# Turning the rows of a decoder layer a quarter at a time, inside the pieces of the first product

## The chip, the cores and the metric

The kernel runs on one core of one Trainium2 chip. The metric is device time in microseconds (us): the median over runs of the whole program. TensorE (PE) does the matrix products and the transposes; VectorE (DVE) and ScalarE (ACT) split operands, add and evict; GpSimd (POOL) computes the inverse root mean squares and issues some transfers; SyncE (SP) issues most of the transfers.

## The reference

One decoder layer on 256 tokens of width 2048, in float32:

```
x = x + 0.5 * post1(SwiGLU_1(pre1(x)))
u = pre_mix(x);  [MLA inputs | MoBA q,k,v] = u @ W_in
y = W_out(concat[RMSNorm(MLA heads), RMSNorm(MoBA heads)])
x = x + post_mix(y)
x = x + 0.5 * post2(SwiGLU_2(pre2(x)))
```

`pre`, `post` are RMSNorms with a gain. The SwiGLUs have width 5632, W_in has 3904 columns, and each of the two attentions has eight heads. The products run over the model width 2048, which is 16 chunks of 128.

## The kernel before

The 256 tokens are two tiles of 128 (`TILES`). Each float32 operand is split in two float32r parts, hi and lo, and each product takes three matmuls (`three_passes`): hi by hi, hi by lo, lo by hi. A weight comes in pieces of 128 x 2048 (four chunks of the contraction, 512 columns each): SP loads `raw`, ScalarE copies it to `w_hi` (`take_high`), VectorE subtracts to get `w_lo` (`take_low`), PE multiplies (`dense_piece`: 4 chunks x 2 tiles x 3 matmuls = 24). `w_hi` and `w_lo` have two slots, so `take_high` of a piece waits until the piece two before it is used.

Where the mixer and where the second FFN begin, the residual is added first, and the rows must be transposed before they can be the stationary operand. The 2048 columns of a row go in four quarters of four chunks. For quarter k: VectorE adds it for both tiles (`add` in `add_residual`, line 1525), PE turns it in eight transposes of 128 x 128 into a PSUM bank (`turn`, line 2110), ScalarE scales the turned chunks by the gain into `act_hi` (`turn_high`, line 854), VectorE makes `act_lo` (`turn_low`, line 1355), and PE uses it in piece k of the first block of weights (`first_block`, `dense_piece`). Each engine has its own queue, in the order of the program text; engines meet at semaphores: `rows_ready` (added), `quad_turned` (turned), `act_hi_ready`, `act_ready` (split), `hi_ready`, `lo_ready` (weights), `piece_used`. Quarters 0 and 2 are turned into banks 6 and 7, quarters 1 and 3 into banks 4 and 5, so that `turn` of quarter 2 or 3 waits for the split of the quarter two before.

VectorE's order at these places, before: add quarters 0 and 1; split quarter 0; `w_lo` of piece 1; add quarter 2; split quarter 1; add quarter 3; `w_lo` of piece 2; split quarter 2; `w_lo` of piece 3; split quarter 3. PE's: turn quarters 0 and 1, piece 0, turn quarter 2, piece 1, turn quarter 3, pieces 2 and 3. ScalarE's, in `mix_in` and in `gate_up`: act_hi of quarters 0 and 1, `w_hi` of piece 2, act_hi of quarter 2, `w_hi` of piece 3, act_hi of quarter 3, the squares of both row tiles (line 863, for the next norm), `w_hi` of piece 4. In the second FFN a sum on VectorE (`join_split`) stands between the split of quarter 3 and `w_lo` of piece 4, and behind the fourth quarter's additions POOL writes the rows to memory (line 827); SP's first loads of the paired operands (line 591) wait for that and for `rs` of the norm.

Of the kernel before, what the change touches and what calls it, by code (L numbers as in the profile page):

```python
# [39 lines left out]
BANK = 512  # L40
# [76 lines left out]
def fills_before(first):  # L117

    return first // RAW - (2 * (UNITS - 1) + DP // RAW) * (first >= IN)


def piece(first, i=0, step=0):


    return Piece(first + step * i, first % RAW, fills_before(first) + (step // RAW) * i, first % 2)
# [54 lines left out]
def build_layer(nc, x, xT_in, stream, paired, gains, post_gains, rope, out):  # L180
    ctx = ExitStack()
    with ctx:  # L182
# [188 lines left out]
        def cut(t, slot, chunks, width):  # L371

            return t[:, slot, 0:chunks * width].rearrange("p (c n) -> p c n", c=chunks)

        def result(block, t):

            return banks[:, 2 * (block % 2) + t, :]

        def tile_of(t):
            return slice(t * P, (t + 1) * P)  # L380

        def quarter(k):
            return slice(k * BANK, (k + 1) * BANK)
# [5 lines left out]
        def turn_at(turn, k, j):  # L389


            bank = ((0, 6, 4, 6) if turn == 2 else (6, 4, 6, 4))[k] + j // 2
            return banks[:, bank, (j % 2) * TOKENS:(j % 2 + 1) * TOKENS]

        def act_split(turn, c):


            if turn == 2 and c < DC // 2:
                return mix_hi[:, c, :], mix_lo[:, c, :]
            return act_hi[:, c, :], act_lo[:, c, :]  # L400

        def turned_chunk(turn, c):

            return xT[:, c, :] if turn == 0 else turn_at(turn, c // 4, c % 4)
# [154 lines left out]
        def rs_of(job, t=TILES - 1):  # L559

            return TILES * job + t + 1
# [779 lines left out]
        def _(dve):  # L1341
            def take_low(pc, width=PIECE):
                dve.wait_ge(hi_ready, pc.index + 1)
                nc.vector.tensor_tensor(w_lo[:, pc.split, 0:width], raw[:, pc.slot, 0:width],  # L1344
                                        w_hi[:, pc.split, 0:width], ALU.subtract).then_inc(lo_ready, 1)

            def turn_low(turn, k, chunks=range(4)):

                for j in chunks:
                    c = 4 * k + j  # L1350
                    if turn == 0 and k == 0:
                        dve.wait_ge(act_hi_ready, j + 1)
                    elif j % 2 == 0:
                        dve.wait_ge(act_hi_ready, DC * turn + c + 2)
                    nc.vector.scalar_tensor_tensor(  # L1355
                        out=act_split(turn, c)[1], in0=turned_chunk(turn, c),
                        scalar=gain[:, DC * turn + c:DC * turn + c + 1], in1=act_split(turn, c)[0], op0=ALU.mult, op1=ALU.subtract).then_inc(act_ready, 1)
# [157 lines left out]
            def add_residual(job, turn, scale_last, following=None):  # L1515

                def add(k, t):
                    if k == 0:  # L1520
                        scale_last(t)
                        dve.wait_ge(rows_landed[t], 16 * 2)
                        dve.wait_ge(rs_ready, rs_of(job, t))
                        dve.wait_ge(y_scaled, scaled_parts[job] - 1 + t)
                    nc.vector.scalar_tensor_tensor(
                        out=rows[:, t, quarter(k)], in0=scaled[:, t, quarter(k)], scalar=rs[:, job, t:t + 1],
                        in1=rows[:, t, quarter(k)], op0=ALU.mult, op1=ALU.add).then_inc(rows_ready, 1)

                for k in range(4):
                    for t in range(TILES):  # L1530
                        add(k, t)
                    if k >= 1:
                        if k == 3:
                            take_low(piece(following + 2))
                        turn_low(turn, k - 1)
                    if k == 1:
                        take_low(piece(following + 1))
                take_low(piece(following + 3))
                turn_low(turn, 3)

            scaled_parts = {R_POST1: 4, R_POST_MIX: 4 + 2 * OUT_BLOCKS}

# [533 lines left out]
            down_proj(GU1, DOWN1, 2, 1)  # L2076
            take_low(piece(IN))
            add_residual(R_POST1, 1, lambda t: scale_down(1, 4, t), IN)
            mix_in()
            latent_up()  # L2080
            attention()
            mix_out()
            add_residual(R_POST_MIX, 3, lambda t: scale_out(OUT_BLOCKS - 1, t), GU2)
            gate_up(GU2)
            down_proj(GU2, DOWN2, 26, 3)
# [4 lines left out]
        def _(pe):  # L2090
            def three_passes(out_ap, hi, lo, rhs_hi, rhs_lo, start, stop, chain=False):

                nc.tensor.matmul(out_ap, hi, rhs_hi, start=start, stop=False, skip_group_check=chain)  # L2093
                nc.tensor.matmul(out_ap, hi, rhs_lo, start=False, stop=False, skip_group_check=chain)  # L2094
                return nc.tensor.matmul(out_ap, lo, rhs_hi, start=False, stop=stop, skip_group_check=chain)  # L2095

            def turn(n_turn, k):

                source = heads if n_turn == 2 else rows
                if n_turn != 2 and k >= 2:  # L2100
                    pe.wait_ge(act_ready, DC * n_turn + 4 * (k - 1))
                if n_turn == 2 and k == 1:
                    pe.wait_ge(peaked, 2 * HEADS)
                if n_turn == 2 and k == 3:
                    pe.wait_ge(act_ready, DC * n_turn + 8)
                for t in range(TILES):
                    pe.wait_ge(rows_ready, 8 * (n_turn - 1) + 2 * k + t + 1)
                    for j in range(4):
                        c = 4 * k + j
                        mm = nc.tensor.transpose(turn_at(n_turn, k, j)[:, tile_of(t)],  # L2110
                                                 source[:, t, c * P:(c + 1) * P], ident[:, :])
                mm.then_inc(quad_turned, 1)

            def dense_piece(pc, i, blk, parity, width=BANK, n_turn=None):

                early = pc.index if isinstance(pc.index, int) and pc.index < 2 else None
                halves = isinstance(pc.index, int) and pc.index == IN + 8
                if halves:
                    pe.wait_ge(mix_lo_half, 1)
                elif early is None:  # L2120
                    pe.wait_ge(lo_ready, pc.index + 1)
                if i == 0 and not (isinstance(blk, int) and blk in (B_GU1, B_GU1 + 1)):
                    pe.wait_ge(taken, blk * 2 - 2)
                rhs_hi, rhs_lo = cut(w_hi, pc.split, 4, width), cut(w_lo, pc.split, 4, width)
                for j in range(4):
                    c = 4 * i + j
                    if halves and j == 2:
                        pe.wait_ge(lo_ready, pc.index + 1)
                    if early == 0 and j < 3:
                        pe.wait_ge(chunk_lo_ready, j + 1)  # L2130
                    elif early == 0:
                        pe.wait_ge(lo_ready, 1)
                    elif early == 1 and j == 0:
                        pe.wait_ge(chunk_lo_ready, 4)
                    elif early == 1 and j == 2:
                        pe.wait_ge(lo_ready, 2)
                    if n_turn is not None:
                        pe.wait_ge(act_ready, DC * n_turn + c + 1)
                    for t in range(TILES):
                        mm = three_passes(result(parity, t)[:, 0:width], act_hi[:, c, tile_of(t)],  # L2140
                                          act_lo[:, c, tile_of(t)], rhs_hi[:, j, :], rhs_lo[:, j, :],
                                          start=(c == 0), stop=(c == DC - 1))
                mm.then_inc(piece_used, 1)

            def first_block(at, blk, n_turn):

                if n_turn:
                    turn(n_turn, 0)
                    turn(n_turn, 1)
                dense_piece(piece(at), 0, blk, 0, BANK, n_turn)  # L2150
                if n_turn:
                    turn(n_turn, 2)
                dense_piece(piece(at + 1), 1, blk, 0, BANK, n_turn)
                if n_turn:
                    turn(n_turn, 3)
                dense_piece(piece(at + 2), 2, blk, 0, BANK, n_turn)
                dense_piece(piece(at + 3), 3, blk, 0, BANK, n_turn)

            def plain_product(stage, v, k):

# [495 lines left out]
```

## Time and profile before

| | |
|---|---|
| time, median of 3 runs | 1759.45 us (1759.31 to 1759.82) |
| span of the profiled execution | 1756.5 us |
| time of the profiled execution beyond its span | not listed; the median lies 2.9 us above the span |
| PE busy | 1737.1 us (99%) |
| VectorE, ScalarE, POOL busy | 1410.7, 1001.8, 65.3 us |
| mean granted clock of PE | 0.998 |

A busy share is over the whole span. A timeline row gives the start and the length in us, engine, line, operation, what is written from what is read, how many instructions are merged, and in brackets the engine's idle time before it with what ended it. A matmul's length reaches past the start of the next: they are pipelined, and the step from start to start is the shorter time.

### The profile page before, as it was taken

What the parts mean: (1) busy time and instruction counts of PE and PEld (TensorE: products, weight loads), DVE (VectorE), ACT (ScalarE), POOL (GpSimd) and SP (SyncE); (2) the same over time, 40 slices, a digit from 0 to 9 for tenths busy, and PEclk for the clock granted to TensorE, in tenths of its full rate; (3) what the DMA queues carried; (4) which work ended last, traced back from release to release, by engine and by line L of the source; (5) the groups of instructions that cost most, each with busy time, mean ns of one, the idle gap of its engine ahead of it and who ended that gap; (6) DMA issues with size and microseconds to landing.
All of it is one profiled execution on the core that took longest, in us unless ns stands there. A gap on an engine that the chain in (4) does not pass through costs nothing. (4 is left out here: it accounts for less than half of the span.)

```text
span 1756.5 us, 21394 instructions
## 1 busy us (share of the span) xinstructions
PE 1737.1 (99%) x7968; PEld 1442.3 (82%) x7968; DVE 1410.7 (80%) x1284; ACT 1001.8 (57%) x979; POOL 65.3 (4%) x99
## 2 busy tenths in 40 slices
PE   9999999999999999999999999999999999999998
PEld 8788888888888888788888878788888888888886
DVE  7888888888888888765578558888888888888887
ACT  6666565555655654543347446555666666555563
POOL 1000000000000000010000000000000000000000
PEclk9999999999999999999999999999999999999999
DMA  9777777777766554355441546777777777666453
GB/s 386 237 257 259 256 256 239 239 239 248 245 234 222 184 215 176 147 219 189 174 162 54 187 171 260 263 240 241 249 249 241 239 246 251 254 232 238 174 191 114
DMA packets 58978, 389.75 MB, mean 222 GB/s; under 512 B 6432, under 2 KB 6688, under 8 KB 16160
## 3 DMA queue, kind: packets, MB, share of 16 engines
q1 hardware_dynamic: 52720, 344.77, 50.1%
q0 software_dynamic: 6048, 44.04, 13.2%
q8 instruction: 44, 0.72, 0.2%
q14 instruction: 22, 0.18, 0.0%
q10 hardware_dynamic: 144, 0.04, 0.0%
HBM read 384.63 MB, written 4.19 MB: 221 GB/s over the span
## 5 line engine op out<-in xcount | busy, mean ns | idle before, releaser
L2093 PE MATMUL banks<-w_hi,act_hi 128*128 128x512 f32 (+1 forms) x1088 | 424.7, 390 | 1.1 <-DVE act_lo L1355 1.1
L2095 PE MATMUL banks<-w_hi,act_lo 128*128 128x512 f32 (+1 forms) x1088 | 421.5, 387 | 0.0
L2094 PE MATMUL banks<-w_lo,act_hi 128*128 128x512 f32 (+1 forms) x1088 | 421.2, 387 | 0.0
L1385 DVE TENSOR_TENSOR op_lo<-quads,op_hi 128x2048 fp32r<-128x2048 f32 x140 | 318.5, 2288 | 43.2 <-ACT op_hi L918 42.8
L918 ACT ACTIVATE op_hi<-quads 128x2048 fp32r<-128x2048 f32 x140 | 266.8, 1919 | 53.3 <-PE banks L2095 21.1
L2287 PE MATMUL banks<-w_hi,hid_split 128*128 128x512 f32 x992 | 275.1, 389 | 0.5 <-DVE hid_split L1616 0.5
L1374 DVE TENSOR_TENSOR w_lo<-raw,w_hi 128x2048 fp32r<-128x2048 f32 x80 | 181.3, 2287 | 78.3 <-ACT w_hi L892 78.3
L1344 DVE TENSOR_TENSOR w_lo<-raw,w_hi 128x2048 fp32r<-128x2048 f32 (+3 forms) x67 | 143.8, 2147 | 121.6 <-ACT w_hi L843 121.6
L2093 PEld LDWEIGHTS banks<-w_hi,act_hi 128*128 128x128 f32 x1088 | 204.6, 188 | 42.1 <-issue 1.8
L2095 PEld LDWEIGHTS banks<-w_hi,act_lo 128*128 128x128 f32 x1088 | 204.4, 188 | 41.7
L2094 PEld LDWEIGHTS banks<-w_lo,act_hi 128*128 128x128 f32 x1088 | 204.6, 188 | 40.0
L892 ACT ACTIVATE w_hi<-raw 128x2048 fp32r<-128x2048 f32 x80 | 153.2, 1914 | 130.2 <-DMA raw<-in_weights 81.1
L843 ACT ACTIVATE w_hi<-raw 128x2048 fp32r<-128x2048 f32 (+3 forms) x67 | 120.6, 1800 | 186.7 <-PE banks L2095 181.6
L1039 ACT ACTIVATE w_hi<-raw 128x2048 fp32r<-128x2048 f32 x63 | 120.8, 1918 | 173.3 <-PE banks L2287 173.3
L2287 PEld LDWEIGHTS banks<-w_hi,hid_split 128*128 128x128 f32 x992 | 185.9, 188 | 40.6 <-DVE hid_split L1616 1.3
L1610 DVE TENSOR_TENSOR w_lo<-raw,w_hi 128x2048 fp32r<-128x2048 f32 x63 | 144.3, 2291 | 60.9 <-ACT w_hi L1039 60.8
L2287 PE MATMUL banks<-w_lo,hid_split 128*128 128x512 f32 x496 | 152.7, 389 | 0.0
L2093 PE MATMUL banks<-op_hi,pair_hi 128*128 128x512 f32 x320 | 126.9, 397 | 0.9 <-DVE op_lo L1385 0.7
L2095 PE MATMUL banks<-op_hi,pair_lo 128*128 128x512 f32 x320 | 124.8, 390 | 0.0
L2094 PE MATMUL banks<-op_lo,pair_hi 128*128 128x512 f32 x320 | 124.6, 389 | 0.0
L2287 PEld LDWEIGHTS banks<-w_lo,hid_split 128*128 128x128 f32 x496 | 93.1, 188 | 19.3
L1627 DVE TENSOR_TENSOR op_split<-raw,op_split 128x1536 fp32r<-128x1536 f32 x56 | 98.1, 1751 | 0.0
(209 smaller groups left out, 2329.8 us busy)
## 6 DMA issues: line engine op xcount, KB each, us to landing
raw<-in_weights SPq DMA_DIRECT2D x203, 1024.0 KB, 5.1
quads<-in_paired SPq DMA_DIRECT2D x80, 1024.0 KB, 10.7
quads<-in_paired POOLq DMA_DIRECT2D x40, 1024.0 KB, 8.5
raw<-in_paired SPq DMA_DIRECT2D x32, 768.0 KB, 5.9
rows<-in_x SPq DMA_DIRECT2D x4, 1024.0 KB, 10.9
raw<-in_weights SPq DMA_DIRECT2D x6, 512.0 KB, 3.5
gain_row<-in_post_gains SPq DMA_DIRECT2D x3, 1024.0 KB, 6.6
raw<-in_weights SPq DMA_DIRECT2D x4, 768.0 KB, 4.1
```

Source lines behind the costliest of these rows:

```text
L843: nc.scalar.activation(w_hi[:, pc.split, 0:width], raw[:, pc.slot, 0:width], ACT.Copy)\
L892: nc.scalar.activation(w_hi[:, turn, :], plain_raw(v, k), ACT.Copy).then_inc(hi_ready, 1)
L918: nc.scalar.activation(op_hi[OP_SLOT[op]][:, :], op_raw(op), ACT.Copy)\
L1039: nc.scalar.activation(w_hi[:, pc.split, :], raw[:, pc.slot, :], ACT.Copy).then_inc(hi_ready, 1)
L1344: nc.vector.tensor_tensor(w_lo[:, pc.split, 0:width], raw[:, pc.slot, 0:width], w_hi[:, pc.split, 0:width], ALU.subtract).then_inc(lo_read ...
L1374: nc.vector.tensor_tensor(w_lo[:, turn, :], plain_raw(v, k), w_hi[:, turn, :], ALU.subtract)\
L1385: nc.vector.tensor_tensor(op_lo[:, slot, :], op_raw(op), op_hi[slot][:, :], ALU.subtract)\
L1610: nc.vector.tensor_tensor(w_lo[:, pc.split, :], raw[:, pc.slot, :], w_hi[:, pc.split, :], ALU.subtract).then_inc(lo_ready, 1)
L2093: nc.tensor.matmul(out_ap, hi, rhs_hi, start=start, stop=False, skip_group_check=chain)
L2094: nc.tensor.matmul(out_ap, hi, rhs_lo, start=False, stop=False, skip_group_check=chain)
L2095: return nc.tensor.matmul(out_ap, lo, rhs_hi, start=False, stop=stop, skip_group_check=chain)
L2287: mm = nc.tensor.matmul(banks[:, b + k, :], lhs, rhs[:, j, quarter(k)], start=n % HALF == 0 and j == 0 and lhs is hi and rhs is rhs_hi, st ...
```

## The change

VectorE: the four quarters are added and split one after the other (add quarter k, `w_lo` of piece k, split quarter k), where before quarter k + 1 was added ahead of the split of quarter k. PE: only quarter 0 is turned ahead of the first piece; quarter i + 1 is turned in the middle of piece i, ahead of its third chunk. ScalarE's, POOL's and SP's text is the same. Both places change (`n_turn` is 1 and 3; in the first FFN it is 0 and the rows come turned from memory).

```
     for k in range(4):
         for t in range(TILES):
             add(k, t)
-        if k >= 1:
-            if k == 3:
-                take_low(piece(following + 2))
-            turn_low(turn, k - 1)
-        if k == 1:
-            take_low(piece(following + 1))
-    take_low(piece(following + 3))
-    turn_low(turn, 3)
+        if k:
+            take_low(piece(following + k))
+        turn_low(turn, k)

 dense_piece:
     for j in range(4):
         c = 4 * i + j
+        if n_turn and i < 3 and j == 2:
+            turn(n_turn, i + 1)

 first_block:
     if n_turn:
         turn(n_turn, 0)
-        turn(n_turn, 1)
-    dense_piece(piece(at), 0, blk, 0, BANK, n_turn)
-    if n_turn:
-        turn(n_turn, 2)
-    dense_piece(piece(at + 1), 1, blk, 0, BANK, n_turn)
-    if n_turn:
-        turn(n_turn, 3)
-    dense_piece(piece(at + 2), 2, blk, 0, BANK, n_turn)
-    dense_piece(piece(at + 3), 3, blk, 0, BANK, n_turn)
+    for i in range(4):
+        dense_piece(piece(at + i), i, blk, 0, BANK, n_turn)
```

## Rows read from the trace of the kernel before

**Rows 1.** The page's first part: busy us, share of the span, instructions.
```profile
PE 1737.1 (99%) x7968; PEld 1442.3 (82%) x7968; DVE 1410.7 (80%) x1284; ACT 1001.8 (57%) x979; POOL 65.3 (4%) x99
```

**Rows 2.** Waits of PE: releaser, us in total, times, longest us.
```profile
PE banks L2110 <- DVE rows L1525: 4.7, 4, 1.7
```

**Rows 3.** Timeline of PE where the mixer begins (start us, us, ...).
```profile
707.73 0.66 PE L2110 MATMUL banks<-ident,rows 128*128 128x128 f32 x4 [0.97 <-DVE rows L1525]
...
710.10 1.98 PE L2110 MATMUL banks<-ident,rows 128*128 128x128 f32 x12 [1.72 <-DVE rows L1525]
...
712.29 0.47 PE L2093 MATMUL banks<-w_hi,act_hi 128*128 128x512 f32 x1 [0.21 <-DVE act_lo L1355]
...
717.84 1.03 PE L2110 MATMUL banks<-ident,rows 128*128 128x128 f32 x8
...
718.63 0.48 PE L2093 MATMUL banks<-w_hi,act_hi 128*128 128x512 f32 x1
```

**Rows 4.** Timeline of VectorE and ScalarE at the same place.
```profile
709.29 2.08 DVE L1525 SCALAR_TENSOR_TENSOR rows<-scaled,rs,rows 128x512 f32<-128x512 f32 x3
...
710.79 3.03 ACT L854 ACTIVATE act_hi<-banks,gain 128x256 fp32r<-128x256 f32 x8 [1.09 <-PE banks L2110]
...
711.66 1.66 DVE L1355 SCALAR_TENSOR_TENSOR act_lo<-banks,gain,act_hi 128x256 fp32r<-128x256 f32 x4 [0.30 <-ACT act_hi L854]
...
715.44 1.41 DVE L1525 SCALAR_TENSOR_TENSOR rows<-scaled,rs,rows 128x512 f32<-128x512 f32 x2
```

**Rows 5.** Timeline of VectorE and ScalarE where the second FFN begins.
```profile
1047.92 1.66 DVE L1355 SCALAR_TENSOR_TENSOR act_lo<-banks,gain,act_hi 128x256 fp32r<-128x256 f32 x4 [0.45 <-ACT act_hi L854]
...
1063.23 1.55 ACT L854 ACTIVATE act_hi<-banks,gain 128x256 fp32r<-128x256 f32 x4
...
1068.61 1.91 ACT L843 ACTIVATE w_hi<-raw 128x2048 fp32r<-128x2048 f32 x1
...
1070.55 2.29 DVE L1344 TENSOR_TENSOR w_lo<-raw,w_hi 128x2048 fp32r<-128x2048 f32 x1 [1.13 <-ACT w_hi L843]
```

**Rows 6.** Timeline of PE where the second FFN begins.
```profile
1044.14 0.66 PE L2110 MATMUL banks<-ident,rows 128*128 128x128 f32 x4 [0.56 <-DVE rows L1525]
...
1046.20 2.63 PE L2110 MATMUL banks<-ident,rows 128*128 128x128 f32 x12 [1.41 <-DVE rows L1525]
...
1048.55 0.77 PE L2093 MATMUL banks<-w_hi,act_hi 128*128 128x512 f32 x1
...
1054.80 1.04 PE L2110 MATMUL banks<-ident,rows 128*128 128x128 f32 x8
...
1061.15 1.03 PE L2110 MATMUL banks<-ident,rows 128*128 128x128 f32 x8
...
1072.92 0.48 PE L2093 MATMUL banks<-w_hi,act_hi 128*128 128x512 f32 x1
```

**Rows 7.** Timeline of ScalarE and VectorE ahead of the mixer's piece 4.
```profile
726.27 1.55 ACT L854 ACTIVATE act_hi<-banks,gain 128x256 fp32r<-128x256 f32 x4
...
731.65 1.26 ACT L843 ACTIVATE w_hi<-raw 128x1280 fp32r<-128x1280 f32 x1
...
732.94 1.49 DVE L1344 TENSOR_TENSOR w_lo<-raw,w_hi 128x1280 fp32r<-128x1280 f32 x1 [2.68 <-ACT w_hi L843]
```

**Rows 8.** Timeline of POOL and SP, second FFN.
```profile
1056.30 1.18 POOL L827 DMA_DIRECT2D out_rows<-rows  x2 [11.00 <-DVE rows L1525]
...
1070.13 14.05 SPq L591 DMA_DIRECT2D quads<-in_paired  x4
```

**Rows 9.** DMA issues there: from, engine, count, KB each, us to landing.
```profile
out_rows<-rows POOLq DMA_DIRECT2D x2, 1024.0 KB, 5.9
```

**Rows 10.** Windows: us; PE, PEld, DVE, ACT, POOL busy; PEclk; DMA; GB/s.
```profile
706.75:712.29 5.54, 2.63 (x17) 1.70 (x17) 4.71 (x8) 4.41 (x8) 0.81 (x2) 1.00 0.30 113
...
1043.58:1046.80 3.22, 1.26 (x9) 0.84 (x8) 2.60 (x5) 2.49 (x3) 0.81 (x2) 0.96 0.89 326
1046.80:1050.20 3.40, 3.40 (x13) 2.93 (x13) 2.95 (x7) 2.90 (x8) 0.00 (x0) 0.53 0.00 0
```

## The prediction

> **What bounds the kernel now.** The page's first part comes first: TensorE (PE) is busy for 1737.1 us of a 1756.5 us span [rows 1]. So little waiting is left, and a change is worth what it takes from PE's waits, less what it adds to PE's own stream. PE's waits, summed by releaser, say where they are: the transposes at the head of the mixer and of the second FFN waited 4.7 us in four waits for the added rows [rows 2], more than any other line. That is the most which a better order at these two places could win.
>
> Next the timeline of PE at the mixer's start [rows 3]. After the last product of the down projection PE idles 0.97 us, does four transposes (first tile of quarter 0), idles 1.72 us, does twelve (second tile of quarter 0, then all of quarter 1), waits 0.21 us and starts the first product at 712.29. Which wait ends last is read from the other engines [rows 4]. VectorE finishes both tiles of quarter 1 in the same run of three additions (709.29 + 2.08 = 711.37) and then itself waits 0.30 us for ScalarE's act_hi; ScalarE starts at 710.79, just when PE has turned quarter 0 (710.10 + 0.66). So the chain that sets 712.29 is: rows of quarter 0, second tile; four transposes; two act_hi; one act_lo; product. The additions of quarter 1 and its eight transposes (to 712.08) stand beside this chain, in time in which VectorE and PE would have waited. The second FFN shows the same chain: act_lo waits 0.45 us for ScalarE at 1047.92 [rows 5], and the first product comes at 1048.55 [rows 6].
>
> **The change, part by part.** I count from the first product (d = 0). The piece from 712.29 to 717.84 is 24 products in 5.55 us, the two pieces after the last turn take (1072.92 - 1061.15 - 0.79) / 2 = 5.5 us each [rows 3, 6]; a turn between pieces costs 0.79 us from its first transpose to the next product (717.84 to 718.63) [rows 3].
>
> *The first start (quarter 1 no longer ahead).* VectorE is free 1.3 us earlier, but act_lo can't start before act_hi, and act_hi not before quarter 0 is turned; neither moves. d stays (712.29 and 1048.55). Gain 0; at most the 1.33 us by which the additions move, at each place, if VectorE were the bound (a rival below); a loss has no cause here, since nothing is put before quarter 0.
>
> *Turn 1 goes from ahead of piece 0 into its middle.* Ahead, it was free. In the middle of the piece it stands between products that have nothing to wait for: +0.8 us at each place. Lower bound 0 (if the transposes overlapped the products about them, which the 0.79 us of rows 3 contradicts), upper 1.03, the whole span of a turn [rows 3]. I take 0.8. Turns 2 and 3 move from between pieces into pieces 1 and 2 at the same price: nothing for PE directly. Sum for PE: 1.6 us.
>
> *Additions and splits, VectorE's and ScalarE's order.* VectorE's steps are: two additions 1.4, one w_lo 2.3, four act_lo 1.65 [rows 4, 5]. In the new order quarter 1 is added by d + 2.35 and wanted by turn 1 at d + 2.75; behind that turn the second half of piece 0 is queued on PE, and w_lo of piece 1 (done d + 4.6) doesn't depend on it. Its act_lo begins at d + 4.7, the first is there by d + 5.2, wanted at d + 6.3. Piece 2's w_hi waits for the end of piece 0 as before; its w_lo ends by d + 10.8, the act_lo's first by d + 11.5, wanted at 12.6. Quarter 3 is added by d + 14.0 and wanted at d + 15.35; its first act_lo is ready at d + 17.7, wanted at 18.9. So no quarter is late, the tightest margin is 0.4 us: cost 0, at most a few tenths for turn 1.
>
> *The stall behind, which the later turn 3 makes.* ScalarE's program order puts the two row squares and then w_hi of piece 4 behind act_hi of quarter 3. In the second FFN, from the start of that act_hi (1063.23) to the end of w_lo (1070.55 + 2.29 = 1072.84) is 9.61 us, and PE takes up piece 4 at 1072.92 [rows 5, 6]: already no slack. Before, turn 3 stood two whole pieces ahead of piece 4; after, only one and a half. From the start of turn 3, w_lo is there after 1.06 (the turn and ScalarE's start) + 9.61 = 10.7 us, PE arrives after 0.79 + 2.75 + 5.5 = 9.04 us: PE waits 1.6 us. In the mixer piece 4 is narrower and the same stretch is 8.16 us (726.27 to 732.94 + 1.49) [rows 7]: 1.06 + 8.16 - 9.04 = 0.2 us. Bounds: 0 if VectorE and ScalarE catch up by means that I don't see, 2.1 and 0.5 us if their queues are half a microsecond later. I take 1.6 + 0.2.
>
> *The spill of rows.* POOL writes the rows out once quarter 3 is added: its issue moves from 1056.30 to about 1048.55 + 14.0 = 1062.6, and lands some 1.2 + 5.9 us later, by 1070 [rows 8, 9]. SP's loads of the operands are queued behind it and behind rs, which now lets them go at 1070.13 [rows 8]. rs comes from the squares, which start with ScalarE's chain 1.7 us later (1048.55 + 15.35 + 1.06 against 1063.23), at about 1071.8. So the spill still lands ahead of rs: cost 0; if it were late, the operands would be, by as much, and they have the time of PE's own stall above.
>
> *The clock.* In the second FFN PE did 1.26 us of work in the 3.2 us before 1046.8, all transposes, and the granted clock is 0.53 in the next 3.4 us, that is 1.2 GHz instead of 2.4 [rows 10]. The first piece there takes 1054.80 - 1048.55 = 6.25 us against 5.55 in the mixer [rows 3, 6]: the dip cost 0.7 us, as about half of it lay under the gap. The mixer's gap is longer (5.54 us) but has 2.63 us of transposes in it, and the clock stayed 1.00 [rows 10]. The change takes 1.3 us of transposes out of the end of each gap (the last eight), leaving 1.3 us in 5.5: that looks like the second FFN before, so I expect a dip in the mixer too. A dip of the same 3.4 us costs 1.7 us if it lies wholly under products, 0.7 if placed as in the second FFN, 0 if it doesn't come; twice the dip costs 3.4. I take 1.5 for the mixer and 0.4 more than now for the second FFN (there from -0.7 to +1.7).
>
> One rule of the Trainium skill speaks against this step. The Trainium skill, "TensorE: Matmul & The Clock Gate", section "Part 4: PE-mode transpose", says that transposes don't count as PE being busy in the way that matmuls do. By that rule removing eight of them from the gap changes nothing for the clock, and the sum would be without the 1.9 us. The mixer before speaks against it: 5.54 us with nothing but transposes on PE, and no dip.
>
> **Sum.** 1.6 (turns) + 1.8 (stalls) + 1.9 (clock) = +5.3 us. The rows are of one execution with a span of 1756.5 us; the median of the runs is 1759.45, so some 2.9 us lie outside the span, or the profiled one was a little quicker; neither touches the sum. 1759.45 + 5.3 = 1764.8 us, its own range 1763.8 to 1766.2.
>
> **Rivals.**
>
> *The clock doesn't change* (the rule above as a mechanism: transposes carry nothing, or the dip falls in the gap). Then +3.4 us: 1762.9; with the present dip gone too 1762.2. For it: where the dip lies against the gap is chance. Against: 1.00 in the mixer and 0.53 in the second FFN with the fuller and the emptier gap. Chance 0.20.
>
> *The clock stays low longer*, since the products that come late don't lift it at once: another 1.7 us at one or both places: 1766.5 to 1768.2. For it: in the second FFN the dip spanned eight busy transposes, which now are gone. Chance 0.12.
>
> *Not slower: the first product comes earlier.* If VectorE's additions of quarter 1, not ScalarE, hold act_lo, d moves 1.33 us forward twice, -2.7, and the shorter gap spares the 1.9 of the clock: +0.7, 1760.2. It decides if the first two act_hi are there by 710.1; the row has the first of them start at 710.79. Chance 0.08.
>
> *The stalls don't add up*: PE's waits further on (here and there 0.3 to 0.7 us) absorb part, or ScalarE gets to piece 4 in time: -1.8, 1763.0. For it: after a stall the loads are further ahead. Against: [rows 6] no slack, and the whole of ScalarE's chain moves. Chance 0.08.
>
> **How the numbers follow.** The forecast has 0.52. Under 0.2% (3.5 us, about what a measurement of this kernel can tell from no change) counts as the same, so from 1763.0 on it is slower. The first rival's 0.20 lies 0.09 below that and 0.11 above, the third's 0.08 half in same and half in faster, the fourth's 0.08 as 0.03 and 0.05. Faster: 0.04. Same: 0.09 + 0.04 + 0.03 = 0.16. Slower: 0.80. The range is 1762.0 to 1767.4: it takes in the first rival and most of the second.
>
> **What would show it.** PE's timeline after: the first product as far behind the last down product as now (5.5 us in the mixer); eight transposes in the middle of pieces 0, 1 and 2, each 0.8 us to the next product; a wait of about 1.6 us of PE for w_lo at piece 4 of the second FFN and 0.2 in the mixer; the wait for rows still 4.7 us; a granted clock near half in the mixer's first 3.4 us. The forecast is wrong if d moves forward, if w_lo of piece 4 comes in time, or if the clock is at 1.00 at both starts.

## The result, and the profile after

The changed kernel takes 1766.22 us (median of six runs, 1764.70 to 1766.53) against 1759.38 us (1759.05 to 1759.82): 6.8 us more, a ratio of 1.0037 with a 95% interval of 1.0025 to 1.0048. On another occasion it was 1766.02 against 1759.40, 1.0039 (1.0025 to 1.0052). Slower was forecast, 1764.8 us in a range of 1762.0 to 1767.4. The sum of 5.3 us was 1.5 us short, and the narrower range beside it, to 1766.2 us, ends where the measured time lies.

The page of the profile after hardly shows it: PE is busy for 2.6 us more, with the same share as in [rows 1].

```profile
PE 1739.7 (99%) x7968; PEld 1443.7 (82%) x7968; DVE 1411.6 (80%) x1284; ACT 1001.7 (57%) x979; POOL 67.2 (4%) x99
```

PE's waits after (releaser, us in total, times, longest us) show two that have grown, for act_lo and for w_lo. The wait for rows is still 4.7 us [rows 2]; nothing of it was won.

```profile
PE banks L2105 <- DVE rows L1525: 4.7, 4, 1.7
PE banks L2088 <- DVE act_lo L1355: 4.2, 3, 1.5
PE banks L2088 <- DVE w_lo L1344: 1.8, 2, 1.5
```

The last two before:

```profile
PE banks L2093 <- DVE act_lo L1355: 1.1, 2, 0.9
PE banks L2093 <- DVE w_lo L1344: 0.3, 1, 0.3
```

The 0.3 us for w_lo that stood there before lies between the mixer's products and the second FFN (760 to 1040 us), in both kernels. So what is new for w_lo is one wait of 1.5 us, at piece 4 of the second FFN. Of the 4.2 us for act_lo, 1.2 lie in the first FFN, whose text didn't change.

The timeline of PE where the mixer begins, after (to be read beside [rows 3]), with the last product of piece 3 and the first of piece 4 at its end:

```profile
708.39 0.66 PE L2105 MATMUL banks<-ident,rows 128*128 128x128 f32 x4 [0.98 <-DVE rows L1525]
...
710.76 0.66 PE L2105 MATMUL banks<-ident,rows 128*128 128x128 f32 x4 [1.72 <-DVE rows L1525]
...
712.96 0.77 PE L2088 MATMUL banks<-w_hi,act_hi 128*128 128x512 f32 x1 [1.54 <-DVE act_lo L1355]
...
718.22 1.16 PE L2105 MATMUL banks<-ident,rows 128*128 128x128 f32 x8
...
719.13 0.48 PE L2088 MATMUL banks<-w_hi,act_hi 128*128 128x512 f32 x1
...
724.72 1.03 PE L2105 MATMUL banks<-ident,rows 128*128 128x128 f32 x8
...
739.91 0.39 PE L2090 MATMUL banks<-w_hi,act_lo 128*128 128x512 f32 x1
740.38 0.41 PE L2088 MATMUL banks<-w_hi,act_hi 128*128 128x320 f32 x1
```

From the first turn to the first product it is 4.57 us, as before (4.56). The eight transposes that filled the end of this gap are gone from it, and PE waits 1.54 us for act_lo instead of 0.21. Then twelve products take 5.26 us (712.96 to 718.22); after turn 1, twenty-four take 5.59. Piece 4 starts 0.47 us after the product before it, where the usual step is 0.23: 0.24 us late, too little for the list of waits. The same in the second FFN (beside [rows 6]), with PE's wait at piece 4 as the last line. There the step to piece 4 is 1.94 us (from 1078.91), which is 1.71 us late.

```profile
1048.73 0.66 PE L2105 MATMUL banks<-ident,rows 128*128 128x128 f32 x4 [0.56 <-DVE rows L1525]
...
1050.79 0.66 PE L2105 MATMUL banks<-ident,rows 128*128 128x128 f32 x4 [1.40 <-DVE rows L1525]
...
1052.98 0.77 PE L2088 MATMUL banks<-w_hi,act_hi 128*128 128x512 f32 x1 [1.54 <-DVE act_lo L1355]
...
1057.39 1.03 PE L2105 MATMUL banks<-ident,rows 128*128 128x128 f32 x8
...
1058.18 0.48 PE L2088 MATMUL banks<-w_hi,act_hi 128*128 128x512 f32 x1
...
1078.91 0.39 PE L2090 MATMUL banks<-w_hi,act_lo 128*128 128x512 f32 x1
1080.85 0.50 PE L2088 MATMUL banks<-w_hi,act_hi 128*128 128x512 f32 x1 [1.55 <-DVE w_lo L1344]
```

VectorE and ScalarE at the mixer's first quarter, then at piece 4 of the second FFN (beside [rows 4, 5]). VectorE has added quarter 0 by 710.71 and then idles 1.62 us until act_hi: the additions that were taken out of this place had been free there. At piece 4, w_hi starts only when the squares are done (the second runs from 1074.65 to 1076.56), and w_lo is there at 1080.79.

```profile
709.96 0.75 DVE L1525 SCALAR_TENSOR_TENSOR rows<-scaled,rs,rows 128x512 f32<-128x512 f32 x1
...
711.46 1.57 ACT L854 ACTIVATE act_hi<-banks,gain 128x256 fp32r<-128x256 f32 x4 [1.09 <-PE banks L2105]
...
712.33 1.66 DVE L1355 SCALAR_TENSOR_TENSOR act_lo<-banks,gain,act_hi 128x256 fp32r<-128x256 f32 x4 [1.62 <-ACT act_hi L854]
...
1076.57 1.90 ACT L843 ACTIVATE w_hi<-raw 128x2048 fp32r<-128x2048 f32 x1
...
1078.50 2.29 DVE L1344 TENSOR_TENSOR w_lo<-raw,w_hi 128x2048 fp32r<-128x2048 f32 x1 [2.61 <-ACT w_hi L843]
```

Windows after, the same columns as [rows 10] (the seventh is the granted clock): the first twelve products at both places, and the gap ahead of the mixer's with the microseconds in which its clock fell and rose again. The clock is at its lower level, 1.2 GHz, under all twelve in the mixer and for most of their time in the second FFN. In the mixer it had fallen between 711 and 712, a good microsecond ahead of the first product, and rose between 718 and 719.

```profile
712.96:718.22 5.26, 5.26 (x12) 4.00 (x13) 4.55 (x6) 0.07 (x1) 0.00 (x0) 0.50 0.00 0
1052.98:1057.39 4.41, 4.41 (x12) 3.48 (x13) 4.41 (x6) 0.07 (x1) 0.00 (x0) 0.61 0.00 0
709.00:712.90 3.90, 0.70 (x5) 0.42 (x4) 2.14 (x4) 2.81 (x5) 0.55 (x1) 0.84 0.12 49
711.00:712.00 1.00, 0.42 (x4) 0.18 (x2) 0.00 (x0) 0.54 (x2) 0.00 (x0) 0.81 0.00 0
718.00:719.00 1.00, 1.00 (x8) 0.80 (x8) 0.00 (x0) 0.00 (x0) 0.00 (x0) 0.77 0.29 118
```

In the two profiled executions the account is as follows. The turns in mid-piece cost 0.91 + 0.79 = 1.7 us. Piece 4 comes 1.71 + 0.24 = 1.95 us late. The twelve products at the lower clock take 5.26 - 2.75 = 2.5 us more in the mixer and 4.41 - 2.75 = 1.7 in the second FFN, less the 0.7 that the dip cost there before: 3.5 us. The first product of the second FFN comes 0.16 us earlier: 4.25 us after the first turn (1048.73 to 1052.98), where it was 4.41 before, with the clock down under the last transposes ([rows 6, 10]). Together 7.0 us.

Counted directly, from the first transpose to the first product of piece 4, the two stretches took 28.23 and 28.78 us before (to 735.96 and 1072.92) and take 31.99 and 32.12 us after (to 740.38 and 1080.85): 7.1 us more. The spans differ by 8.4 us (1764.9 and 1756.5). The other 1.3 us lie in code that is the same in both kernels, 0.66 us of it before the mixer (the last products of the down projection start at 706.80, against 706.14). The profiled execution after took 1766.53 us, 1.6 more than its span. If the same lies around the span before, that execution was at 1758.1, quicker than the six timed runs in this comparison (from 1759.05).

### The profile page after: what moved, and what is told of

The parts are those of the page before. It is cut to its first block and busy times, and to the rows that moved or that the text cites. A ratio compares the mean times of both kernels' runs of the same rounds, so it can differ in the third digit from the quotient of the medians.

```text
span 1764.9 us, 21394 instructions
## 1 busy us (share of the span) xinstructions
PE 1739.7 (99%) x7968; PEld 1443.7 (82%) x7968; DVE 1411.6 (80%) x1284; ACT 1001.7 (57%) x979; POOL 67.2 (4%) x99
```

## The experiments

All ratios are to the kernel before, whose medians on these occasions were 1758.62 to 1759.40 us.

**Quarter 1 ahead again.** VectorE adds quarters 0 and 1 first, PE turns both ahead of piece 0, quarters 2 and 3 stay in mid-piece.

```
-                    if n_turn and i < 3 and j == 2:
+                    if n_turn and 0 < i < 3 and j == 2:
                         turn(n_turn, i + 1)
...
                     turn(n_turn, 0)
+                    turn(n_turn, 1)
```

> The changed kernel, but quarter 1 is added and turned ahead of piece 0 again (quarters 2 and 3 stay in mid-piece). My theory (1.6 us for turn 1, 1.8 us for the stall at piece 4, some 3 us for the clock): the turn's cost and most of the clock's go, the stall stays: 1.9 us above the kernel before, about 1761.3, PE waiting 1.5 us for w_lo of piece 4 in the second FFN, and no dip of the clock in the mixer. Rival A (the dips are chance and have nothing to do with the transposes in the gap): the turns' 1.6 us go, 1764.6. Rival B (the loss is made by turning quarters 2 and 3 in mid-piece): 1766.2.

Measured: 1761.07 us, ratio 1.0013 (1.0004 to 1.0022), 2.4 us above the kernel before. Two thirds of the loss is gone. In the mixer the clock under piece 0 is 1.00; PE's wait at piece 4 is as in the changed kernel. The two stretches from the first transpose to piece 4 take 1.95 us more than before, which is what piece 4's lateness alone came to above. Rivals A and B fall. The windows of piece 0 in the mixer and in the second FFN, and PE's timeline at piece 4:

```profile
712.36:717.90 5.54, 5.54 (x25) 4.59 (x26) 5.54 (x10) 1.53 (x5) 0.00 (x0) 1.00 0.17 64
1049.35:1055.00 5.65, 5.65 (x24) 4.69 (x24) 5.65 (x10) 1.64 (x5) 0.00 (x0) 0.93 0.17 36
```

```profile
1075.12 0.50 PE L2092 MATMUL banks<-w_hi,act_hi 128*128 128x512 f32 x1 [1.52 <-DVE w_lo L1344]
```

**Unread transposes where turn 1 stood.** They write the banks that turn 1 will write later, and nobody reads what they write.

```
                     turn(n_turn, 0)
+                    for n in range(8):
+                        nc.tensor.transpose(turn_at(n_turn, 1, n % 4)[:, tile_of(n // 4)],
+                                            rows[:, n // 4, (n % 4) * P:(n % 4 + 1) * P], ident[:, :])
```

> The changed kernel, with eight transposes of quarter 0 that nothing reads, where turn 1 stood (behind turn 0, ahead of piece 0). My theory: the clock behaves as in the kernel before, so about 3 us below the changed kernel, 1763 (before + 1.6 turns + 1.9 stall). Rival A (chance): unchanged, 1766.2, the granted clock near 0.5 under piece 0 in the mixer.

Measured: 1761.17 us, ratio 1.0015 (1.0006 to 1.0024), 2.5 us above the kernel before, some 4 less than the changed kernel. That is a microsecond better than expected; the dip that the second FFN had before is gone here too. Work with no use, put in a wait, made the program shorter. The timeline of PE: the fills end inside the gap, and PE still waits 0.67 us for act_lo, so the first product isn't held; the windows of the first twelve products show the clock at 1.00 at both places. Rival A falls. This separates the clock from all else, since the real turn 1 is still in mid-piece. What it doesn't separate is whether the amount of work in the gap counts or the shorter wait at its end (0.67 us instead of 1.54). Turn 1 comes 2.82 us behind the first product here, as the prediction had it, and doesn't wait for rows.

```profile
709.85 0.66 PE L2105 MATMUL banks<-ident,rows 128*128 128x128 f32 x4 [1.72 <-DVE rows L1525]
710.35 1.04 PE L2147 MATMUL banks<-ident,rows 128*128 128x128 f32 x8
712.05 0.47 PE L2088 MATMUL banks<-w_hi,act_hi 128*128 128x512 f32 x1 [0.67 <-DVE act_lo L1355]
...
714.87 1.04 PE L2105 MATMUL banks<-ident,rows 128*128 128x128 f32 x8
```

```profile
712.05:714.87 2.82, 2.82 (x13) 2.28 (x14) 2.82 (x6) 0.07 (x1) 0.00 (x0) 1.00 0.00 0
...
1049.40:1052.20 2.80, 2.77 (x12) 2.31 (x13) 2.80 (x6) 0.09 (x1) 0.00 (x0) 1.00 0.00 0
```

**w_hi of piece 4 ahead of the squares.** In `mix_in`, shown here, and in the same way in `gate_up`.

```
+                take_high(piece(IN + 4), 4 * LAT)
                 for t in range(TILES):
                     square(rows[:, t, :], junk[:, :], t, 0)
-                take_high(piece(IN + 4), 4 * LAT)
```

> The changed kernel, with ScalarE's w_hi of piece 4 ahead of the two row squares. My theory: the wait of PE for w_lo of piece 4 goes (1.5 us in the second FFN, 0.2 in the mixer), 1764.4. Rival C (a stall there is given back further on, as the loads are then further ahead): 1766.2.

Measured: 1763.23 us, ratio 1.0026 (1.0015 to 1.0036), 4.6 us above the kernel before, 2.0 less than the changed kernel (6.6). The wait for w_lo falls from 1.8 to the 0.3 us that stood there before the change, and VectorE makes w_lo of piece 4 right behind the sum. The step to piece 4 is the usual 0.23 us in the mixer and in the second FFN. Nothing was given back further on, so rival C falls.

```profile
PE banks L2085 <- DVE w_lo L1341: 0.3, 1, 0.3
```

```profile
1072.54 2.28 DVE L1468 TENSOR_TENSOR normed<-act_hi,act_lo 128x2048 f32<-128x2048 f32 x1
1074.84 2.29 DVE L1341 TENSOR_TENSOR w_lo<-raw,w_hi 128x2048 fp32r<-128x2048 f32 x1
```

**PE's half alone.** The changed kernel with `add_residual` of before.

> The changed kernel's PE order with VectorE's order of before (quarter k+1 added ahead of the split of quarter k). My theory: VectorE's order costs nothing and wins nothing, 1766.2 as the changed kernel. Rival D (part of the loss is that the additions come later): 1 to 2 us below, 1764.5.

Measured: 1765.02 us, ratio 1.0037 (1.0024 to 1.0051), 6.3 us above the kernel before: nearly the whole loss, without VectorE's half. PE's wait for w_lo is 1.8 us here as well. The time doesn't exclude rival D, which would be 4.8 to 5.8 us above; against it speaks only the trace, in which PE waits for no rows and no act_lo behind the first product in either kernel.

**VectorE's half alone.** The kernel before with the changed `add_residual`.

> The kernel before with VectorE's new order alone (quarter k added only when quarter k-1 is split); PE turns quarters 0 and 1 ahead of piece 0 as before. My theory: harmless for VectorE, but PE's turn 1, ahead of the first product, now waits for the additions of quarter 1, which come behind the split of quarter 0: the first product 3.2 us later at each place, turn 3 another 1.1 us late, so 8.6 us above the kernel before, and more where the clock falls in the longer gap: 1768. Rival (VectorE's order alone is harmless, as in the changed kernel): within 1 us of the kernel before.

Measured: 1768.23 us, ratio 1.0054 (1.0040 to 1.0069), 9.6 us above the kernel before. The chain comes as it was worked out: PE waits 3.29 us for quarter 1 ahead of the first product, and a little for quarter 3 (0.39 us; 1.1 were expected). The clock falls in the longer gap and is at its lower level under the first products at both places, so piece 0 takes 6.44 and 6.52 us (5.55 and 6.25 before). The rival falls: VectorE's order is harmless only together with PE's: it puts the additions of quarter 1 behind a split that itself waits.

```profile
PE banks L2105 <- DVE rows L1525: 12.0, 8, 3.3
```

```profile
714.02 1.97 PE L2105 MATMUL banks<-ident,rows 128*128 128x128 f32 x8 [3.29 <-DVE rows L1525]
...
728.95 1.23 PE L2105 MATMUL banks<-ident,rows 128*128 128x128 f32 x8 [0.39 <-DVE rows L1525]
```

**Stall and clock both taken out of the changed kernel.** w_hi of piece 4 ahead of the squares, the unread transposes where turn 1 stood, and eight more of quarter 0 between its two tiles, shown here.

```
                 for t in range(TILES):
+                    if n_turn != 2 and k == 0 and t == 1:
+                        for n in range(8):
+                            nc.tensor.transpose(turn_at(n_turn, 0, n % 4)[:, tile_of(1)],
+                                                rows[:, 0, (n % 4) * P:(n % 4 + 1) * P], ident[:, :])
                     pe.wait_ge(rows_ready, 8 * (n_turn - 1) + 2 * k + t + 1)
```

> The changed kernel with w_hi of piece 4 ahead of the squares, and with eight unread transposes both in the gap between the two tiles of quarter 0 and behind them. My theory: stall and clock are gone, turn 1 in mid-piece stays: 1.6 us above the kernel before, less what a dip there costs the kernel before (0.7 to 1.3 us): 0.3 to 0.9 us above, about 1759.3. Rival (the three terms aren't additive, something fourth is in the 6.8 us): 2 us or more above.

Measured: 1758.18 us, ratio 0.9997 (0.9988 to 1.0006): 0.4 us below the kernel before, which can't be told from it, and a little better than expected. The clock under the first twelve products is 1.00 at both places. No fourth term is needed.

```profile
712.80:715.64 2.84, 2.83 (x13) 2.29 (x14) 2.84 (x6) 0.07 (x1) 0.00 (x0) 1.00 0.00 0
1049.88:1052.73 2.85, 2.85 (x13) 2.29 (x14) 2.85 (x6) 0.07 (x1) 0.00 (x0) 1.00 0.00 0
```

**The gap filled in the kernel before.** The edit just shown, alone.

> The kernel before with eight unread transposes of quarter 0 between its two tiles, in the 1.4 to 1.7 us in which PE waits. My theory: the dip in the second FFN goes, 0.7 us below the kernel before at least and 1.3 at most. Rival A (dips are chance): no difference.

Measured: 1757.19 us, ratio 0.9994 (0.9984 to 1.0003): 1.4 us below, and the interval still reaches 1, so the time alone doesn't exclude rival A. The profile has no dip: the clock under the second FFN's piece 0 is 1.00, where [rows 10] had 0.53 just before and under its start.

```profile
1048.34:1053.91 5.57, 5.57 (x25) 4.54 (x26) 5.57 (x9) 1.52 (x5) 0.00 (x0) 1.00 0.19 32
```

**The wait ahead of the first tile filled as well.** Four unread transposes of the identity there, eight between the tiles.

> As the one before, and four more unread transposes ahead of the first tile of quarter 0. My theory: as the one before, 0.7 to 1.3 us below the kernel before, with fewer dips left over. Rival E (the unread transposes end late and hold the first turn): 0.5 us or more above the kernel with fills between the tiles alone.

Measured: 1756.51 us, ratio 0.9990 (0.9980 to 0.9999). It is 2.1 us below the kernel before, by an interval that just ends under 1, and some 8.7 below the changed one. Rival E falls. What the four transposes ahead of the first tile add can't be told: the two stretches up to piece 4 take 56.2 us with them and without (57.0 before).

These two kernels also price turn 1 in mid-piece, against the kernel above in which everything but its place was set right (1758.18, same occasion): 1.67 us against this one, 0.99 against fills between the tiles alone. Other small differences are in these times, so they bound it only roughly. In the traces the two stretches differ by 1.75 and 1.81 us.

**The changed kernel once more.**

> The changed kernel as it is, on the same chip as the version with filled gaps. My theory: 6.5 us above the kernel before (turn 1 in mid-piece 1.6, stall 2.0, clock some 3), with PE at half clock under most of the first half of piece 0 at both places. Rival A (the dips are chance): no dip at one of the two places in the profile.

Measured: 1766.02 us, ratio 1.0039 (1.0025 to 1.0052); in this profile too the clock falls at both places: the first twelve products take 5.25 us in the mixer and 4.43 in the second FFN. Rival A falls.

**Filled gaps, and w_hi of piece 4 ahead of the squares, on the kernel before.**

> The kernel before with both gaps filled with unread transposes, and with w_hi of piece 4 ahead of the squares. In the kernel before that w_lo came just in time, so my theory: the same as with the filled gaps alone, 2 us below the kernel before, 1756.5. Rival F (the later squares hold rs and with it piece 5): 0.5 us or more above that.

Measured: 1757.09 us, ratio 0.9985 (0.9976 to 0.9994), 2.3 us below the kernel before and faster than it. From the filled gaps alone (0.9990) it can't be told apart, as expected, and of rival F nothing is seen.

## Why the prediction was right, and where it was short

- **The first product doesn't come earlier.** Right for the mixer: 4.57 us from the first turn to it, against 4.56, and VectorE's idle time ahead of act_lo grew from 0.30 to 1.62 us. In the second FFN it came 0.16 us earlier (4.25 against 4.41), as the clock was no longer down under the transposes ahead of it. The rival by which the additions held act_lo falls on this row.
- **Turn 1 in mid-piece, 1.6 us.** Right: 0.91 us in the mixer, where the lower clock lasted into it, and 0.79 in the second FFN. Between whole kernels it came out at 1.0 to 1.7 us.
- **The splits keep up.** Right: after piece 0 PE has no wait for rows or act_lo in the trace, and VectorE's old order makes no difference that can be told. The tight margin, 0.4 us at turn 1, wasn't tried by this trace, as the slow products put turn 1 off to 4.4 and 5.3 us behind the first product; the kernel with the fills has it at 2.8, without a wait.
- **The stall at piece 4, 1.6 + 0.2 us.** Right: piece 4 came 1.71 us late in the second FFN and 0.24 in the mixer; w_lo was there 10.7 us after the start of turn 3, as worked out, and some 2 us came back when w_hi went ahead of the squares.
- **The spill of rows costs nothing.** Nothing in PE's waits after speaks of a late load. POOL issued the spill at 1068.97, not at the 1062.6 worked out, since all of this came later (the first product by 4.4 us, the additions of quarter 3 by another 1.7). By the 6.1 us to landing that the list of transfers has for it, it was there by 1076.3; SP's loads of the operands went at 1077.61, when rs was there (1077.58). It was not tried by itself.
- **The clock, 1.9 us.** That the transposes taken out of the gap bring a dip was right; the size is the term that was too small. In the mixer 1.5 us were put down, for a dip of about 3.4 us. It was about twice as long (by the windows, from 711.6 to 718.5), came ahead of the first product, lasted into turn 1, and cost 2.5 us under the first twelve products. In the second FFN 0.4 more than before were put down, 1.0 was measured. Together 3.5 us in the profiled executions.

So the forecast's own sum was not quite what came. The second rival, a clock that stays low longer, was given a chance of 0.12 and is what happened in the mixer; its 1766.5 us for one place lies nearer to the measured 1766.22 than the forecast's 1764.8. The range held since it had been made to take in most of that rival. Why the dip is longer in the mixer than in the second FFN isn't shown. In the profile of PE's half alone, with the same order on PE, it was about as long at both places (709.4 to 716.2 and 1050.7 to 1057.5).

The first rival, that transposes in the gap make no difference, falls by the fill: eight transposes that do nothing but run took some 4 us off. The Trainium skill says in "Part 4: PE-mode transpose" of "TensorE: Matmul & The Clock Gate" that transposes don't count as PE being busy in the same way. These rows don't agree with it for float32 transposes of 128 x 128 (`nc.tensor.transpose`).

What stays open is how often the clock falls at each place in the timed runs, which keep no trace by stage. They do keep the mean granted clock of the run. Of 65 runs of the kernel before on the three occasions of the experiments, 26 had 0.997 and the others 0.998, and by their medians the 26 were 0.7 to 0.9 us longer; with the gap filled no run was below 0.998, and most had 0.999. So the clock does fall by different amounts from run to run of the same kernel, and the profiled one before (0.998, about 1758.1 us) was one of the better ones. That would fit the fills' gain of 2 us where the two stretches in the profile show only 0.8; how much of the gain is the clock's isn't shown.

## What to carry to other kernels

Before moving work out of a stretch in which its engine waits, ask what it costs where it goes: a step that stands beside a longer chain is free, and the same step between products that wait for nothing costs what it takes up to the next product, here 0.8 us for eight transposes. When a step is moved later, follow what is queued behind it on the other engines to the next meeting point; a chain without slack (here 0.08 us at piece 4) gives all of the delay back as a wait. And look at the granted clock before and after TensorE's waits: here work in a wait of a few microseconds, ahead of a long run of products, kept the clock up and was worth some 4 us in the changed kernel, though nobody read it.

## What was not expected of the hardware

Unread transposes in PE's waits shortened the kernel before by 2 us. With 4.29 us of work in the 5.17 us ahead of the second FFN's first product (1043.00 to 1048.17) the clock was 1.00 through the gap and through piece 0, where the kernel before had 0.53 around its first product. And in the changed kernel's mixer the lower clock, which had set in ahead of the first product, outlasted 5.26 us of back-to-back products, where in the second FFN, before and after, it went up again within piece 0. The windows of the kernel with both waits filled:

```profile
1043.00:1048.17 5.17, 4.29 (x30) 3.04 (x29) 4.15 (x7) 3.99 (x8) 0.82 (x3) 1.00 0.57 203
1048.17:1053.74 5.57, 5.57 (x25) 4.54 (x26) 5.57 (x9) 1.52 (x5) 0.00 (x0) 1.00 0.13 26
```
